# A decoder step on one core: a new order of the first part (weights first, three K buffers, V between the prompt heads)

**Profiler page.** One profiled execution on the slowest core, in us unless ns is written; L12 is line 12 of the kernel. 1 busy time (PEld: TensorE's weight loads), 2 busy tenths in 40 slices (PEclk: granted clock), 3 DMA queues, 4 the chain that ended last, 5 costly groups with the idle time before them and its releaser, 6 DMA issues.

```text
span 541.1 us, 9293 instructions
## 1 busy us (share of the span) xinstructions
PE 484.2 (89%) x3669; PEld 443.0 (82%) x3669; DVE 367.8 (68%) x477; ACT 233.2 (43%) x428; POOL 156.5 (29%) x85
## 2 busy tenths in 40 slices
PE   3959996979859989978966998999999999999997
PEld 1848895869759769957654788899999999999997
DVE  3146999999999774799441685797777774444440
ACT  6344564225346424404175335744544443434330
POOL 4555563756547524702110506300000000000000
PEclk9969999789898969979996899999999999999999
DMA  9983775476936846716989926598898999699900
GB/s 284 381 289 117 270 275 177 180 271 230 354 111 213 260 156 222 250 74 253 342 337 351 311 89 223 161 306 303 246 354 294 282 305 282 234 254 306 294 11 20
DMA packets 86235, 130.87 MB, mean 242 GB/s; under 512 B 2806, under 2 KB 82076, under 8 KB 83620
## 3 DMA queue, kind: packets, MB, share of 16 engines
q1 hardware_dynamic: 82669, 93.99, 54.5%
q0 software_dynamic: 2992, 35.95, 17.7%
q10 hardware_dynamic: 543, 0.51, 0.3%
HBM read 128.05 MB, written 24.74 MB: 282 GB/s over the span
## 4 chain that ended last, share of the span: by engine, by line
PE 56%; DVE 21%; DMA 9%; issue 9%; ACT 3%; POOL 1%; SPq 1%; ACTq 0%; DVEq 0%
PE ps L943 34%; DVE ca L1362 6%; DVE kv L1326 5%; DMA raw<-in_w_in 5%; DMA kv<-in_cache_v,pidx 3%; PE ps L631 3%; PE ps L632 3%; PE ps L633 3%; DVE stdq L1317 3%; PE ps L760 2%; PE ps L821 2%; PE ps L852 2%; DVE sm L1330 1%; DMA raw<-in_w_out 1%; PE ps L692 1%
## 5 line engine op out<-in xcount | busy, mean ns | idle before, releaser
L575 POOL TENSOR_TENSOR rawlo<-raw,whi 128x1024 fp32r<-128x1024 f32 x53 | 131.4, 2493 | 113.5 <-ACT whi L1029 113.4
L631 PE MATMUL ps<-acts,whi 128*128 128x264 f32 x424 | 130.9, 309 | 18.3 <-POOL rawlo L575 12.6
L632 PE MATMUL ps<-acts,whi 128*128 128x264 f32 x424 | 125.7, 297 | 0.0
L633 PE MATMUL ps<-acts,rawlo 128*128 128x264 f32 x424 | 125.2, 295 | 0.0
L631 PEld LDWEIGHTS ps<-acts,whi 128*128 128x128 f32 x424 | 85.8, 202 | 26.1 <-POOL rawlo L575 14.7
L1622 DVE TENSOR_TENSOR ws<-fraw,ws 128x1024 fp32r<-128x1024 f32 x64 | 78.1, 1221 | 40.2 <-ACT ws L1224 40.1
L943 PE MATMUL ps<-as,ws 128*128 128x264 f32 x768 | 94.7, 284 | 0.0
L943 PEld LDWEIGHTS ps<-as,ws 128*128 128x128 f32 x768 | 93.3, 188 | 0.2
L943 PE MATMUL ps<-hs,ws 128*128 128x264 f32 x768 | 93.2, 284 | 0.0
L943 PEld LDWEIGHTS ps<-hs,ws 128*128 128x128 f32 x768 | 92.9, 188 | 0.1
L632 PEld LDWEIGHTS ps<-acts,whi 128*128 128x128 f32 x424 | 85.8, 202 | 0.1
(11 more groups left out here) (226 smaller groups left out, 523.2 us busy)
## 6 DMA issues: line engine op xcount, KB each, us to landing
fraw<-in_w_ff SPq DMA_DIRECT2D x32, 1024.0 KB, 8.1
raw<-in_w_in SPq DMA_DIRECT2D x14, 1536.0 KB, 8.2
out_dk_s<-in_state_dil_k SPq DMA_DIRECT2D x8, 1023.5 KB
out_dv_s<-in_state_dil_v SPq DMA_DIRECT2D x8, 1023.5 KB
raw<-in_w_out SPq DMA_DIRECT2D x2, 1536.0 KB, 8.8
ebias<-bias_rows SPq DMA_DIRECT2D x4, 512.0 KB, 7.6
out_dk_s<-in_state_dil_k SPq DMA_DIRECT2D x8, 255.5 KB
out_dv_s<-in_state_dil_v SPq DMA_DIRECT2D x8, 255.5 KB
```

Source lines behind the costliest of these rows:

```text
L575: pool.tensor_tensor(raw_unit(u, rawlo), raw_unit(u), whi[u % WR][:, :, :].bitcast(F32), ALU.subtract).then_inc(wlo_ready, 1)
L631: pe.matmul(out, hi, acts[0][:, k], start=k == 0, stop=False)
L632: pe.matmul(out, hi, acts[1][:, k], start=False, stop=False)
L633: return pe.matmul(out, lo, acts[0][:, k], start=False, stop=k == KD - 1)
```

**Timings so far.**

- Time, median of 3 runs (lowest to highest): 539.73 us (538.67 to 539.84)
- Span of the profiled execution (its times below): 541.1 us
- TensorE matmul busy: 484.2 us (89%), 3669 matmuls
- VectorE busy: 367.8 us (68%)
- ScalarE busy: 233.2 us (43%)
- GpSimd busy: 156.5 us (29%)
- DMA: 130.87 MB, mean 242 GB/s

**Reference program.**

```python
h = RMSNorm(x);  z = h @ w_in      # 1024 -> 5760: conv value/gate | dilated q,k,v | MoBA q,k,v | three gate logits
A: GLU -> causal depthwise conv, width 31 -> LayerNorm -> swish -> 384 -> 1024
B: dilated sliding-window attention, 3 groups of 4 heads x 32, combined by their softmax denominators
C: block-sparse attention (MoBA), 4 heads x 64: own block + the top 3 past blocks by q . mean_k(block)
x += (sum_b sigmoid(gate_b) * branch_b) @ w_out
x += relu(RMSNorm(x) @ w_ff1)^2 @ w_ff2
# a sample's keys and values come from a paged cache of 2048 positions (8 samples x 2 MB of K and of V) and from
# window states, which are also copied out, moved on by one position
```

**Patch.**

- Loads: the weights are issued before any K; K of the cache is loaded into three buffers instead of two, each load put after a unit on GpSimd; the bias table comes after the second unit. Two chunks of `w_out` get buffers of their own, are issued ahead of the first copy of states; the second copy and the copies of group 0 move to the end of the program.
- The start: TensorE does nine matmuls on ones, then turns x itself (not the scaled x), and the rms is spread over the partitions by matmuls on a diagonal; VectorE multiplies. The later eight turns of x for the residual are gone. The first unit runs its products on `whi` before the remainder is there.
- The deviations of q and k stay in PSUM instead of a buffer of their own; their squares get four buffers instead of two.
- Small TensorE jobs can be put in the middle of a unit; the positions count half units. Five of eight V multiplications lie between the prompt heads inside the 45 units.
- VectorE scores all cached K, the states and the block choice before the taps; 15 of 24 gates get their sigmoid where they leave PSUM, and the other nine get it in two instructions.

```diff
-        squ = sb("squ", [P, 2, T])
+        squ = sb("squ", [P, 4, T])
...
-        xnat = sb("xnat", [P, 3, D], at=gates_at)
-        hot = sb("hot", [P, NHOT], at=gates_at + 3 * D * 4)
+        hot = sb("hot", [P, NHOT], at=gates_at)
+        kv2_at = gates_at + 3 * KD * T * 4 - ROWS * MW * 4
+        qkv_at = place[0]
         qkv = sb("qkv", [P, 15, T])
+        hx = sb("hx", [P, KD, T], at=qkv_at + 7 * T * 4)
...
-        kv = [sb(f"kv{s}", [P, ROWS * MW]) for s in range(2)]
-        stk = sb("stk", [P, NG, NS, P], at=kv_at)
+        kv = [sb(f"kv{s}", [P, ROWS * MW], at=kv2_at if s == 2 else None) for s in range(3)]
+        stk = sb("stk", [P, NG, NS, P], at=kv2_at + 4 * 1024)
         stv = sb("stv", [P, NG, NS, P], at=raw_at)
-        stdq = sb("stdq", [P, 4, T])
...
-        xs = sb("xs", [P, 3, D], at=logits_at)
+        xnat = sb("xnat", [P, 3, D], at=logits_at)
+        dgx = sb("dgx", [P, 3, P], at=uext_at + 4 * 1024)
+        warm = sb("warm", [P, P], at=uext_at + 8 * 1024)
...
-        fraw = [sb(f"fraw{s}", [P, 2 * D], at=raw_at + (3 + s) % 4 * 2 * D * 4) for s in range(4)]
+        fraw = [sb(f"fraw{s}", [P, 2 * D], at=raw_at + s * 2 * D * 4) for s in range(4)]
+
+        wo_at = {18: qkv_at, 19: kv_at + ROWS * MW * 4 + 4 * 1024}
+        wo = {c: sb(f"wo{c}", [P, 3 * D], at=at) for c, at in wo_at.items()}
+        wolo = {c: sb(f"wolo{c}", [P, 3 * D], F32R, at=at) for c, at in wo_at.items()}
...
+        SPREAD_AT_BANK = [(4 + n // 2 % 2, n % 2 * MW) for n in range(NS)] + [((6, 7, 4, 5)[n % 4], 0) for n in range(NS)]
+
+
+        WARM = 9
+        MS_AT = [2, 4, 6, 8, 17, 21, 25, 29, 33, 37]
+        BIAS_AT = 11
+        NAT_AT = {5: (0,), 7: (1,), 15: (2, 3), 17: (4, 5), 23: (6,), 27: (7,), 31: (8,), 35: (9,), 39: (10,), 43: (11, 12),
+                  45: (13,), 47: (14, 15), 49: (16,), 51: (17,), 53: (18, 19), 55: (20,)}
+        SPREAD_AT = {8: (0, 1, 2, 3), 20: (4, 5), 36: (6, 7), 52: (8, 9), 54: (10,), 57: (11,), 59: (12, 13, 14, 15)}
+        CHAIN = 62
+        SCORES_AT, EXP_AT, SCALE_AT, TURN_AT, VALUES_AT = [64, 77, 87], [69, 81], [73, 83], [75, 85], [77, 87]
+        EXPS_AT, DEN_AT = 72, 75
+        V_AT = [73, 75, 79, 83, 89]
+        DIL_STEP = 5
+
+        HOT_AT = 1
+        KV_AT = [0, 2, 4, 9, 12, 16, 20, 23, 25, 28, 32, 38, 39, 42, 44, 44, 44]
+        G_SIG = 15
...
-            for c in list(range(BR0)) + [BR1, BR0, WO0]:
+            for c in list(range(BR0)) + [BR1, WO0, BR0]:
...
+            load(NCH - 1)
+            load(NCH - 2)
             copy_state(0)
-            copy_state(1)
...
-            load(NCH - 2)
-            load(NCH - 1)
...
+            sp.wait_ge(br_done, KD)
             for s in range(4):
-                sp.wait_ge(wo_done, (3, 6, 8, 8)[s])
+                if s == 3:
+                    sp.wait_ge(wo_done, 3)
                 load_ff(0, s, False)
...
             load_and_store(3, False)
+            copy_state(1)
+            for src, dst in ((state[0][0], state[0][2]), (state[0][1], state[0][3])):
...
-            load_kv(0)
-            pool.dma_start(hot[:, :], A["hot"]).then_inc(hot_in, 16)
-            load_kv(1)
             for u in range(NU + KD):
                 low(u)
                 for s, at in enumerate(KV_AT):
                     if at == u:
-                        load_kv(s + 2)
+                        load_kv(s)
+                if u == HOT_AT:
+                    pool.dma_start(hot[:, :], A["hot"]).then_inc(hot_in, 16)
...
+            def warm_up():
+                pe.wait_ge(warm_ready, 1)
+                for _ in range(WARM):
+                    pe.matmul(ps[:, 5, 0:P], warm[:, :], warm[:, :], start=True, stop=True)
+
+            def turn_x():
                 pe.wait_ge(first_in, 16)
-                pe.wait_ge(x_scaled, 3)
-                for i in range(KD):
-                    if i >= 4:
-                        pe.wait_ge(h_ready, i - 3)
-                    for t, n in ((0, P), (1, P), (2, NS)):
-                        ins = pe.transpose(ps[:, 4 + i % 4, t * P:t * P + n], xs[0:n, t, i * P:(i + 1) * P],
-                                           ident[0:n, 0:n])
-                    ins.then_inc(h_turned, 1)
-
-            def turn_x(i):
-
-                if i >= 2:
-                    pe.wait_ge(x_copied, i - 1)
-                bank = 2 + i % 2
-                if i < 2:
-                    pe.wait_ge(bias_copied, 2)
+                for t in range(2):
+                    pe.wait_ge(x_in[t], 16)
+                    for i in range(KD):
+                        ins = pe.transpose(ps[:, 2 + i // 2, i % 2 * SEQ + t * P:i % 2 * SEQ + (t + 1) * P],
+                                           xnat[:, t, i * P:(i + 1) * P], ident)
+                    if t == 0:
+                        pe.wait_ge(x_in[2], 16)
+                        for i in range(KD):
+                            pe.transpose(ps[:, 1, T + i * NS:T + (i + 1) * NS], xnat[0:NS, 2, i * P:(i + 1) * P],
+                                         ident[0:NS, 0:NS])
+                ins.then_inc(x_turned, 1)
+
+            def spread_rms():
                 for t, n in ((0, P), (1, P), (2, NS)):
-                    ins = pe.transpose(ps[:, bank, t * P:t * P + n], xnat[0:n, t, i * P:(i + 1) * P], ident[0:n, 0:n])
-                ins.then_inc(x_turned, 1)
+                    pe.wait_ge(dgx_ready, (2, 3, 1)[t])
+                    ins = pe.matmul(ps[:, 1, t * P:t * P + n], warm[0:n, :], dgx[0:n, t, 0:n], start=True, stop=True)
+                ins.then_inc(r_spread, 1)
...
             def unit(j):
-                pe.wait_ge(wlo_ready, j + 1)
+                if j:
+                    pe.wait_ge(wlo_ready, j + 1)
+                else:
+                    pe.wait_ge(whi_ready, 1)
+                    for k in range(KD):
+                        pe.wait_ge(h_ready, k + 1)
+                        pe.matmul(ps[:, 0, 0:T], whi[0][:, k], acts[0][:, k], start=k == 0, stop=False)
+                        pe.matmul(ps[:, 0, 0:T], whi[0][:, k], acts[1][:, k], start=False, stop=False)
+                    pe.wait_ge(wlo_ready, 1)
+                    for k in range(KD):
+                        ins = pe.matmul(ps[:, 0, 0:T], raw_unit(0, rawlo)[:, k], acts[0][:, k], start=False, stop=k == KD - 1)
+                    ins.then_inc(z_done, 1)
+                    return
+                if j == 1:
+                    pe.wait_ge(x_copied, 1)
+                    pe.wait_ge(xr_ready, KD // 2 + 1)
                 if j >= 2:
                     pe.wait_ge(z_evac, j - 1)
                 for k in range(KD):
-                    if j == 0:
-                        pe.wait_ge(h_ready, k + 1)
+                    if k == KD // 2:
+                        between(2 * j)
                     ins = exact(ps[:, j % 2, 0:T], j, k)
                 ins.then_inc(z_done, 1)
...
             def deviation(q):
                 sc.wait_ge(ms_done, q + 1)
-                if q >= 4:
-                    sc.wait_ge(qn_done, q - 3)
-                sc.activation(stdq[:, q % 4], ps[:, 6 + q % 2, 0:T], ACT.Sqrt, bias=cst("eps")).then_inc(std_done, 1)
+                sc.activation(ps[:, 6 + q % 2, 0:T], ps[:, 6 + q % 2, 0:T], ACT.Sqrt, bias=cst("eps")).then_inc(std_done, 1)
...
+                if at in V_AT:
+                    n = V_AT.index(at)
+                    if n:
+                        turn_moba(n - 1)
+                    values_moba(n)
...
+            turn_moba(4)
+            values_dilated()
+            turn_probs(2)
+            turn_dilated()
+            values_moba(5)
+            values_prompt(2)
+            scores(3)
+            turn_moba(5)
+            values_moba(6)
+            conv_mean()
+            turn_moba(6)
+            values_moba(7)
+            conv_var()
+            turn_probs(3)
+            turn_moba(7)
+            values_prompt(3)
...
+            high(0)
             for i in range(KD):
-                sc.wait_ge(h_turned, i + 1)
-                sc.activation(acts[0][:, i], ps[:, 4 + i % 4, 0:T], ACT.Copy, scale=par("g_mix", i)).then_inc(hin_hi, 1)
-                if i == 2:
-                    high(0)
+                sc.wait_ge(xr_ready, 2 + i // 2)
+                sc.activation(acts[0][:, i], hx[:, i], ACT.Copy, scale=par("g_mix", i)).then_inc(hin_hi, 1)
+            x_out(-1)
             sc.dma_start(scv[:, :, :], A["state_conv"].rearrange("l n t c -> (l n t) c").rearrange(
                 "(s q) c -> q s c", s=2)).then_inc(state_in, 16)
-            for u in range(1, WR):
+            high(1)
+            for b in range(KD // 2):
+                x_out(b)
...
+            def gates_out():
+                for b in range(2):
+                    lo, hi = (G_SIG, 2 * KD) if b == 0 else (2 * KD, 3 * KD)
+                    sc.activation(gates[:, lo:hi], gates[:, lo:hi], ACT.Sigmoid).then_inc(gate_ready, 1)
...
-                v.tensor_scalar(xs[0:n, t], xnat[0:n, t], ssx[0:n, t:t + 1], None, ALU.mult).then_inc(x_scaled, 1)
```

(217 more changed lines are left out.)

187 lines of the change are left out of this document (79 added, 108 removed).

**After the run.** The kernel now needs 5.5% less time.

The changed kernel takes 509.57 us, the median of its runs, against 539.2 us before: a ratio of 0.945, 95% interval 0.9403 to 0.9497. Timed again on another chip, it gave 0.9354 (0.928 to 0.9429). A ratio leaves out the executions that ran in a slower state at a lower granted clock, so it need not be the quotient of the two medians. The two profiled executions lie further apart than the medians, 504.5 against 541.1 us: the profiled one of after was the fastest of its runs (506.36 us). So stretches of the two traces are compared here, and their sum is about 7 us more than the medians differ.

The account below looks back on a forecast made before the run. Up to about 331 us, no engine was taken to bound the kernel throughout. Savings of 30 us before the branches and 6 us at `w_out`, less 1 us for copies, made 35 us: 504 us, range 488 to 520 us.

Parts of the forecast that it names:

- The limit without waits: From 13.5 us to the branches: TensorE's 241.6 us of work without waits would reach them at 255 us, 41 us earlier.
- The wait that is kept: At the block choice: TensorE arrives before VectorE has finished all K, so about 11 us of the 41 us stays as waiting.
- fewer waits to raise the clock: Before the branches: less waiting lifts TensorE's clock from 0.89; no size in us of its own.
- the start of the branches: Stretch up to the branches: 30 us saved, what is left of 41 us after about 11 us of wait.
- Weights first: At the start: K scoring can begin after unit 4, at an estimated 33 us instead of 44.7 us; no separate saving given.
- The wait for `w_out`: At the load of `w_out`: the 7.41 us wait should go, some 6 us, as its chunks are issued before the copies.
- The copies at the end: Copies moved to the end of the program lie beside the last units and cost about 1 us.
- The sum: Whole kernel: 30 us plus 6 us minus 1 us, 35 us saved, giving 504 us.

**Why the prediction was right, and where its terms were off.**

**The main cause.** The kernel became 29.6 us faster (539.2 to 509.57 us) because TensorE waits less before the branch projections: its idle time there fell from 40.85 to 19.95 us in the two traces (23.9 us in a second trace of the changed kernel); its busy time fell by 11.5 us as well, of which more below. The idle time went ahead of the first V product. In each pair of windows the first ends where that product starts, the second at the branches; first before, then after:

```profile
13.50:241.00 227.50, 197.42 (x1371) 176.86 (x1372) 184.40 (x175) 95.53 (x206) 122.37 (x56) 0.91 0.65 228
241.00:296.00 55.00, 44.23 (x438) 31.27 (x437) 29.14 (x70) 25.14 (x55) 8.29 (x6) 0.90 0.77 291
```

```profile
13.50:172.30 158.80, 149.52 (x1032) 137.29 (x1034) 134.49 (x111) 84.54 (x172) 103.55 (x52) 0.91 0.83 304
172.30:263.60 91.30, 80.62 (x739) 64.44 (x740) 69.35 (x140) 45.83 (x96) 21.51 (x13) 0.93 0.61 225
```

Idle time is 30.1 us before and 9.3 us after in the first, 10.8 and 10.7 us in the second. Most of the 30.1 us goes back to VectorE, though TensorE stood mostly at other engines. 9.9 us of it (6.03 and 3.82 us) were waits for remainders of GpSimd, which had itself stood at K loads until VectorE was through with one of the two K buffers; 5.5 us were a wait for ScalarE, which had stood until VectorE had the maxima of the prompt logits; 5.6 us were waits for VectorE itself. 6.1 us were the late weights at the start. The two holds of GpSimd and the one of ScalarE, before:

```profile
92.22 0.94 POOL L568 DMA_INDIRECT kv<-in_cache_k,pidx  x1 [9.35 <-DVE sm L1330]
114.30 0.94 POOL L568 DMA_INDIRECT kv<-in_cache_k,pidx  x1 [5.61 <-DVE sm L1330]
159.19 0.61 ACT L1125 ACTIVATE logits<-logits,nmax 128x384 f32<-128x384 f32 x1 [6.33 <-DVE nmax L1533]
```

That the gain hangs on two orders is shown by taking them back. In the new order VectorE finishes all K scores and the block choice before the taps; with 13 taps put back ahead of the block choice the kernel took 526.35 us (0.9678 of before instead of 0.945 or 0.9354), and TensorE waited 16.9 us in one piece. And five of eight V products stand inside the weight units; with three of these put behind the units again it took 529.71 us (0.9761 of before). With both undone, 0.9968 of before is left, 1 within its interval. These runs tell what each order is worth in the new kernel, whose other jobs are placed for it, and not how the 29.6 us divide: they open waits of 16.9 us for VectorE and 6.7 us for a V load, while before the longest of either kind were 2.4 and 1.4 us. What the third K buffer and the new places of the K loads brought is not shown; no run took them away alone.

**The limit without waits.** The prediction added up TensorE's work from 13.5 us to the branches, 241.6 us, and took 255 us as the earliest start of the branches, 41 us ahead of 296 us. That reading was right: TensorE was the engine to fill, and the branches started at 263.3 us.

**The wait that is kept.** It expected 11 us of wait, because TensorE would come to the block choice before VectorE had finished K. That wait did not come, and this step was wrong: VectorE's last K product started at 125.6 us, TensorE reached the block choice only at about 147 us, and it was VectorE that waited there, 3.75 us for TensorE:

```profile
147.14 0.48 DVE L1485 SCALAR_TENSOR_TENSOR ln<-ps,bias 128x32 f32<-128x32 f32 x4 [3.75 <-PE ps L747]
```

TensorE's idle time was 19.95 us all the same, in several places, none longer than 4.2 us. The longest ahead of the block choice was 3.8 us at 115.8 us, five units earlier, for a remainder of weights on GpSimd. The chain shows GpSimd held there by the state loads, which had to wait until VectorE gave a K buffer free:

```profile
105.99 4.34 DVE sm L1415
110.62 2.78 POOL stk L592 x3
113.40 2.38 POOL rawlo L601
```

The error was made good, by luck, because busy time fell too, by 11.5 us, which no term had held apart. About 6.9 us of that are the turns of x, whose two groups before took 2.7 and 4.2 us in that stretch and which are now done once, before 13.5 us. The rest, 4.6 us, is less than the 7 us by which the busy time of two traces of the changed kernel differs (230.15 us at a granted clock of 0.92, 223.20 us at 0.95). The prediction also expected fewer waits to raise the clock: over the stretch it was 0.91 before, and 0.92 and 0.95 in the two traces after. 30 us were forecast for the start of the branches, and 32.4 us came.

**Weights first.** The prediction named the earlier K start, 33 instead of 44.7 us, first among what the change does, without a price of its own. K did start at 35.1 us, but with the K loads put first again the kernel took 510.97 us, 0.9411 of before against 0.945 and 0.9354 for the whole change: as far as the times show, this step brought nothing, though a gain of up to some 7 us is not excluded. In the one trace of that run the K products started at 41.7 us, TensorE waited 4.9 us at the start that it does not wait with weights first, and the branches came 5 us later, so a gain of a few us stays possible and unproven. The 24.63 us that the chain of before showed for one weight load were taken for a queue that an order could empty. But from 8 to 40 us the DMA engines are full or nearly so in either order, at 376 GB/s with weights first and 334 GB/s with K first, some 11 to 12 MB in those 32 us. That what is loaded earlier pushes back something else is argued from this, not shown.

**The wait for `w_out`.** Six us were forecast, because the chain of before held 7.41 us of a load of `w_out` and the chunks are now issued before the copies. That step was wrong: a load in the chain was taken for a wait of TensorE, which was busy 6.00 of 6.00 us from 324 to 330 us, beside most of that load (from 320.99 us on). 4.1 us came (52.8 to 48.7 us from branches to feed-forward), and from elsewhere: with all copies put ahead of those chunks the stretch was still 49.0 us from its first to its last product, and the time did not rise (0.9422 of before). What is left of the change there is that the chunks have buffers of their own and need not wait for the branches; no run took those away, so this is argued and not shown. TensorE did the same 292 matmuls in 46.18 instead of 49.54 us, at a granted clock of 1.00 instead of 0.94; only 0.7 us of idle time went.

**The copies at the end.** They were to cost 1 us. From the start of the last feed-forward product to the end of the span it is 4.2 us with the change (500.3 to 504.5 us) and 4.3 us before (536.8 to 541.1 us), so they cost nothing there.

**The sum.** 35 us were forecast. The two profiled executions differ by 36.6 us, the medians by 29.6 us. So the sum was right for the traces, from one of which its terms were read, and 5.4 us too large for the medians: 504 us lies 5.6 us under the median of 509.57 us. That it came so near is partly luck, because the 11 us of wait at the block choice, the busy time that was left out and the load of `w_out` were errors that nearly cancel: 9 us more idle time than the 11 us, 11.5 us less busy time, 2 us less at `w_out`.

**What to carry to other kernels.**

When an engine in the middle of a chain (here VectorE) is full and the one behind it waits, look first at what it does ahead of the result that others wait for: in the new kernel, putting about 20 us of work that nobody waits for ahead of the block choice cost 12 to 17 us, without any work added. Put the products that need loads of their own where their consumer engine has other work, so that loads and waits are hidden by it. Before reordering loads because of a long wait at the start, look at the DMA share of that stretch: here it was full in either order, and weights first brought 0 to 7 us. And read an undone part as what it is worth in the schedule built around it: both orders undone gave back the whole time, but through other waits than those of before.

**What the runs showed of the hardware.**

- TensorE's granted clock fell behind an idle stretch, and once with no idle time shown before it. Two windows of after: in the first, TensorE had idled 3.83 us; in the second it was busy all 8.0 us. It was busy without a break from 126 to 138 us too, at a clock of 1.00, and from 136.04 to 139.42 us, as the clock fell, it ran eight spreads of a query (8 x 384), whose results VectorE multiplied.

```profile
112.00:123.00 11.00, 7.17 (x22) 5.24 (x23) 11.00 (x4) 1.48 (x3) 8.39 (x5) 0.61 0.76 243
138.00:146.00 8.00, 8.00 (x37) 6.85 (x35) 4.64 (x4) 0.97 (x2) 2.96 (x2) 0.57 1.06 377
```

  In the second, matmuls of 264 columns start 0.22 us apart up to 144.79 us (the lower level, 1.2 GHz) and 0.12 us apart from 145.16 us on (2.4 GHz).

  The Trainium skill, "TensorE: Matmul & The Clock Gate", section "Part 1: The HAM clock gate", names two states of the clock, half and full rate, set by how busy the engine has been; the two spacings agree with the two rates, but the busy time that the trace shows does not account for the second fall.

- The same product on VectorE, 128 x 768 with both operands in SBUF, took 4.84 us before and 6.65 us after, and in both GpSimd ran three subtractions beside it. First before, then after:

```profile
118.27 4.84 DVE L1346 TENSOR_TENSOR uext<-ca,cb 128x768 f32<-128x768 f32 x1
115.26 7.02 POOL L575 TENSOR_TENSOR rawlo<-raw,whi 128x1024 fp32r<-128x1024 f32 x3
```

```profile
114.57 6.65 DVE L1431 TENSOR_TENSOR uext<-ca,cb 128x768 f32<-128x768 f32 x1
113.38 7.01 POOL L601 TENSOR_TENSOR rawlo<-raw,whi 128x1024 fp32r<-128x1024 f32 x3
```

  The product ended 0.83 us after the third subtraction both times (123.11 and 122.28 us, 121.22 and 120.39 us), however long before it had started. 0.83 us is also what it would take alone, as an estimate from VectorE's product of K with 4096 columns (4.41 us) by the number of columns. So VectorE stood until GpSimd's whole row of three was through.

  The Trainium skill, "SBUF — State Buffer", section "SBUF: two separate sides", has it that VectorE with two SBUF inputs and GpSimd reading SBUF share a port pair that one of them holds for a whole instruction. The trace is in line with that, and shows that VectorE did not get its turn between two subtractions; no run here took GpSimd's work away.
